# A streaming encoder layer: two norms alternating tile by tile, and the last stage as one block

## What was changed

The first block loads three tiles only; the other six are issued in the block of the first norm, behind its gain. In `norm_transpose` ScalarE and VectorE go tile by tile: VectorE subtracts tile t and then scales tile t+3. The third norm and `input_embedding` become one block: the weights come by rows of 128 (one row of blocks at a time, four buffers) and are all kept split, products are 512 columns wide, the first three half tiles are summed row by row of the weights, and each later tile is transposed between the products of the tile before it. The last tile is a group of its own in the final norm. The functions of before stand above, so most of their removed lines are left out here.

```diff
 ...
     return x_prompt[0].rearrange("(t p) d -> p t d", p=128), x_sample.rearrange("b s d -> (b s) d")
+def load_tokens(P, e, t):
+    rows_p, rows_s = token_rows(P.a["x_prompt"], P.a["x_sample"])
+    e.dma_start(P.h[:, t, :], rows_p[:, t] if t < NPT else rows_s).then_inc(P.h_in[t // 3], 16)
+
+
 def load_and_constants(P):
     nc, a = P.nc, P.a
     zeroed, made = (P.ctx.enter_context(nc.semaphore(x)) for x in ("ident_zeroed", "ident_made"))
 ...
     with nc.Block() as block:
         @block.sync
         def _(e):
-            rows_p, rows_s = token_rows(a["x_prompt"], a["x_sample"])
-            for t in range(NT):
-                e.dma_start(P.h[:, t, :], rows_p[:, t] if t < NPT else rows_s).then_inc(P.h_in[t // 3], 16)
+            for t in range(3):
+                load_tokens(P, e, t)
         @block.gpsimd
         def _(e):
 ...
             @block.sync
             def _(e):
                 e.dma_start(gbc[:], gain.rearrange("(a n) -> a n", a=1).broadcast_to([128, D])).then_inc(gain_in, 16)
+                if loading:
+                    for t in range(3, NT):
+                        load_tokens(P, e, t)
                 if beside is not None:
                     beside(e)
             @block.scalar
             def _(e):
-                def squares(i):
-                    if loading:
-                        e.wait_ge(P.h_in[i], 3 * 16)
-                    for t in range(i * 3, i * 3 + 3):
-                        if t >= 2:
-                            e.wait_ge(squared, t - 1)
-                        nc.scalar.activation(junk[:, t % 2], P.h[:, t], ACT.Square,
-                                             accum_out=stat[:, t:t + 1]).then_inc(squared, 1)
+                def squares(t):
+                    if loading and t % 3 == 0:
+                        e.wait_ge(P.h_in[t // 3], 3 * 16)
+                    if t >= 2:
+                        e.wait_ge(squared, t - 1)
+                    nc.scalar.activation(junk[:, t % 2], P.h[:, t], ACT.Square,
+                                         accum_out=stat[:, t:t + 1]).then_inc(squared, 1)
                 def root(i):
                     e.wait_ge(mean_ready, i + 1)
                     of = slice(i * 3, i * 3 + 3)
                     nc.scalar.activation(rstd[:, of], stat[:, of], ACT.Sqrt).then_inc(rooted, 1)
+                def hi(t):
+                    e.wait_ge(transposed, t + 1)
+                    nc.scalar.activation(tile_of(xhi, t), pt[:, t % 3], ACT.Copy).then_inc(hi_done, 1)
+
+                for t in range(3):
+                    squares(t)
                 root(0)
+                for t in range(3, 6):
+                    squares(t)
+                root(1)
+                for t in range(3):
+                    hi(t)
+                    squares(t + 6)
+                hi(3)
+                root(2)
+                for t in range(4, NT):
+                    hi(t)
             @block.vector
             def _(e):
 ...
                     s3 = stat[:, i * 3:i * 3 + 3]
                     nc.vector.tensor_scalar(s3, s3, 1.0 / D, EPS, ALU.mult, ALU.add).then_inc(mean_ready, 1)
+                def invert(i):
                     e.wait_ge(rooted, i + 1)
                     r3 = rstd[:, i * 3:i * 3 + 3]
                     nc.vector.reciprocal(r3, r3).then_inc(rstd_ready, 1)
+
+                def norm(t):
+                    e.wait_ge(rstd_ready, t // 3 + 1)
+                    if t >= 3:
+                        e.wait_ge(transposed, t - 2)
+                    h_t, u = P.h[:, t], t % 3
+                    parts = [(un[:, u], h_t, gbc[:])]
+                    if blocks:
+                        parts = [(un[:, u].rearrange("p (c r d) -> p r c d", c=QC, r=QR)[:, r],
+                                  *(x[:, r * QC * QD:(r + 1) * QC * QD].rearrange("p (c d) -> p c d", d=QD)
+                                    for x in (h_t, gbc[:]))) for r in range(QR)]
+                    for dst, x, g in parts:
+                        last = nc.vector.scalar_tensor_tensor(out=dst, in0=x, scalar=rstd[:, t:t + 1], in1=g,
+                                                              op0=ALU.mult, op1=ALU.mult)
+                    last.then_inc(normed, 1)
+
+                def lo(t):
+                    e.wait_ge(hi_done, t + 1)
+                    nc.vector.tensor_tensor(tile_of(xlo, t), pt[:, t % 3], tile_of(xhi, t).bitcast(F32),
+                                            ALU.subtract).then_inc(lo_done, 1)
+
+                def keep_plain(t):
+                    if plain is not None and t < GT:
+                        nc.vector.scalar_tensor_tensor(out=plain[:, t], in0=P.h[:, t], scalar=rstd[:, t:t + 1],
+                                                       in1=gbc[:], op0=ALU.mult, op1=ALU.mult)
+
+                mean(0)
+                invert(0)
+                e.wait_ge(gain_in, 16)
+                for t in range(3):
+                    norm(t)
+                mean(1)
+                for t in range(NT):
+                    lo(t)
+                    keep_plain(t)
+                    if t == 0:
+                        invert(1)
+                    if t == 3:
+                        invert(2)
+                    if t + 3 < NT:
+                        norm(t + 3)
+                    if t == 2:
+                        mean(2)
             @block.tensor
             def _(e):
+                for t in range(NT):
+                    e.wait_ge(normed, t + 1)
+                    if t >= 3:
+                        e.wait_ge(lo_done, t - 2)
+                    for k in range(KC):
+                        last = nc.tensor.transpose(pt[:, t % 3, k], un[:, t % 3, k * 128:(k + 1) * 128], P.ident[:])
+                    last.then_inc(transposed, 1)
 def three_passes(nc, out, w, x, first, last):
 ...
                 sums(NG - 1, 1, False, True)
 ...
+def input_embedding(P):
     nc, a = P.nc, P.a
+    PK = a["w_ple"].shape[1] // 128
+    NB, HALF, RAWS = KC + PK, D // 2, 4
+    ORDER = (*range(KC, NB), *range(KC))
+    GROUPS = ((0, 1, 2), (3, 4, 5), (6, 7), (8,))
     with ExitStack() as ctx:
         def sb(n, shape, d=F32):
             return ctx.enter_context(nc.sbuf_tensor(f"ie_{n}", shape, d))
         s = lambda n: ctx.enter_context(nc.semaphore(f"ie_{n}"))
+        raw = sb("raw", [128, RAWS, D])
+        whi, wlo = sb("whi", [128, NB, D], F32R), sb("wlo", [128, NB, D], F32R)
+        ptok = sb("ptok", [128, NT, PK * 128])
         phi, plo = sb("phi", [128, PK, T], F32R), sb("plo", [128, PK, T], F32R)
+        xhi, xlo = sb("xhi", [128, 2, KC, 128], F32R), sb("xlo", [128, 2, KC, 128], F32R)
+        un = sb("normed", [128, 2, D])
+        gate = sb("gate", [128, 3, HALF])
         junk = sb("squares", [128, D])
+        gple, gfin = sb("gple", [128, D]), sb("gfin", [128, D])
         stat, rstd = sb("stat", [128, NT]), sb("rstd", [128, NT])
+        fstat, frstd = sb("fstat", [128, NT]), sb("frstd", [128, NT])
+        sums = ctx.enter_context(nc.psum_tensor("ie_sums", [128, 6, 512], F32))
+        pt = ctx.enter_context(nc.psum_tensor("ie_pt", [128, KC, 128], F32))
+        gate_sum, p_sum = lambda n: sums[:, n % 3], lambda n: sums[:, 3 + n % 3]
+        p_turned = [sums[:, 2 * i:2 * i + 2].rearrange("p b c -> p (b c)")[:, 0:384 * PK]
+                    .rearrange("p (t k n) -> p k t n", k=PK, n=128) for i in range(3)]
 ...
         with nc.Block() as block:
             @block.sync
             def _(e):
+                p_rows, s_rows = token_rows(a["p_prompt"][0], a["p_sample"][0])
+                e.dma_start(ptok[:, 0:NPT], p_rows).then_inc(p_in, 16)
+                e.dma_start(ptok[:, NPT], s_rows).then_inc(p_in, 16)
+                e.dma_start(gple[:], a["g_ple"][0].rearrange("(a n) -> a n", a=1).broadcast_to([128, D])
+                            ).then_inc(gple_in, 16)
+                for i, k in enumerate(ORDER):
+                    if i >= RAWS:
+                        e.wait_ge(wlo_done, i - RAWS + 1)
+                    w, row = ("w_ple_gate", k) if k < KC else ("w_ple", k - KC)
+                    e.dma_start(raw[:, i % RAWS], a[w][0, row * 128:(row + 1) * 128]).then_inc(w_in[i % RAWS], 16)
+                e.dma_start(gfin[:], a["g_final"].rearrange("(a n) -> a n", a=1).broadcast_to([128, D])
+                            ).then_inc(gfin_in, 16)
                 yp, ys = token_rows(P.out["y_p"], P.out["y_s"])
                 for t in range(NT):
                     e.wait_ge(out_ready, t + 1)
 ...
             @block.scalar
             def _(e):
+                f = nc.scalar.activation
 ...
+                def w_hi(i):
+                    e.wait_ge(w_in[i % RAWS], (i // RAWS + 1) * 16)
+                    f(whi[:, ORDER[i]], raw[:, i % RAWS], ACT.Copy).then_inc(whi_done, 1)
+                def x_hi(t):
+                    e.wait_ge(x_t, t + 1)
+                    if t >= 2:
+                        e.wait_ge(summed, 2 * (t - 1))
```

(287 more changed lines are left out.)

13 lines of the change are left out of this document (removed).

## The computation

```python
z = rmsnorm(h, g_mix) @ w_in                 # then two recurrent mixers
h = h + cat(mixers(z)) @ w_out
h = h + peer(rmsnorm(h, g_ffn))              # top-16 of 128^2 experts, 8 heads
h = h + (p @ w_ple) * sigmoid(rmsnorm(h, g_ple) @ w_ple_gate)   # p is 256 wide
y = rmsnorm(h, g_final)
```

## Where the time went without the edit

| | |
|---|---|
| median of 3 runs | 3548.76 us (3548.75 to 3559.03) |
| the profiled execution | 3547.42 us, span 3545.7 us, mean granted clock 0.949 |
| TensorE busy | 3208.4 us (90%) |
| VectorE busy | 2721.5 us (77%) |
| ScalarE busy | 1060.0 us (30%) |
| first norm, up to the split of its last tile | 0 to 42.8 us |
| second norm | 690.9 to 728.3 us |
| last stage: norm, splits, products, final norm and stores | 3361.4 to 3545.7 us |

### Its profile

One profiled execution on the slowest core, in us unless ns is written; L12 is line 12 of the kernel. 1 busy time (PEld: TensorE's weight loads), 2 busy tenths in 40 slices (PEclk: granted clock), 3 DMA queues, 4 the chain that ended last, 5 costly groups with the idle time before them and its releaser, 6 DMA issues. The chain is left out here.

```text
span 3545.7 us, 52166 instructions
## 1 busy us (share of the span) xinstructions
PE 3208.4 (90%) x17880; PEld 2925.1 (82%) x17880; DVE 2721.5 (77%) x4971; ACT 1060.0 (30%) x1422; POOL 966.2 (27%) x796
## 2 busy tenths in 40 slices
PE   6999467889979999999999987699999999999988
PEld 6999345689979999999999977678888888888788
DVE  3000795368888999999999978489999989998853
ACT  3111553221122222345555521122222222222233
POOL 0000000000002555444444456233443333333300
PEclk9999667989989999999999999899999999999989
DMA  3322321011145999999999999799999999999711
GB/s 109 92 91 77 118 84 55 20 29 38 27 128 181 291 281 284 288 296 322 325 315 320 327 333 353 264 350 337 360 364 357 340 346 355 356 350 355 247 64 54
DMA packets 411355, 822.91 MB, mean 232 GB/s; under 512 B 40704, under 2 KB 262800, under 8 KB 403856
## 3 DMA queue, kind: packets, MB, share of 16 engines
q1 hardware_dynamic: 300688, 419.27, 36.1%
q0 software_dynamic: 110592, 402.70, 33.5%
HBM read 696.74 MB, written 125.12 MB: 232 GB/s over the span
## 5 line engine op out<-in xcount | busy, mean ns | idle before, releaser
L232 PE MATMUL ea_pa<-rest_hi,ea_uhi 128*128 128x384 f32 x2048 | 706.6, 345 | 87.3 <-DVE ea_ulo L1458 84.3
L1177 POOL DMA_INDIRECT h<-in_peer_u,ga_rows x384 | 552.6, 1439 | 703.5 <-DVE ea_acc L1585 469.4
L234 PE MATMUL ea_pa<-rest_hi,ea_ulo 128*128 128x384 f32 x2048 | 693.7, 339 | 0.0
L233 PE MATMUL ea_pa<-rest_lo,ea_uhi 128*128 128x384 f32 x2048 | 693.6, 339 | 0.0
L1177 POOL DMA_INDIRECT eo_ring<-in_peer_v,ga_rows x384 | 406.7, 1059 | 686.6 <-DVE h L1871 630.4
L1871 DVE SCALAR_TENSOR_TENSOR h<-eo_ring,eo_share,h 128x1024 f32<-128x1024 f32 x384 | 490.0, 1276 | 1.0 <-DMA eo_ring<-in_peer_v,ga_rows 1.0
L1585 DVE CUSTOM_DVE_ANT_0 h<-h,plain 128x1024 f32<-128x1024 f32 x384 | 454.1, 1217 | 44.6 <-DMA h<-in_peer_u,ga_rows 44.4
L232 PEld LDWEIGHTS ea_pa<-rest_hi,ea_uhi 128*128 128x128 f32 x2048 | 391.9, 191 | 97.9 <-issue 60.8
L233 PEld LDWEIGHTS ea_pa<-rest_lo,ea_uhi 128*128 128x128 f32 x2048 | 392.5, 192 | 0.0
L234 PEld LDWEIGHTS ea_pa<-rest_hi,ea_ulo 128*128 128x128 f32 x2048 | 391.4, 191 | 0.0
L1807 ACT ACTIVATE eo_phi<-eo_prod 128x512 fp32r<-128x512 f32 x192 | 121.6, 633 | 760.6 <-DVE eo_prod L1845 707.5
(11 more groups left out here) (319 smaller groups left out, 6191.5 us busy)
## 6 DMA issues: line engine op xcount, KB each, us to landing
ea_raw<-in_peer_u SPq DMA_DIRECT2D x512, 128.0 KB, 6.8
region<-in_peer_v SPq DMA_DIRECT2D x128, 512.0 KB, 10.4
act_scratch<-ea_stage SPq DMA_DIRECT2D x128, 384.0 KB, 5.3
w_scratch<-region SPq DMA_DIRECT2D x24, 2048.0 KB, 12.0
region<-w_scratch SPq DMA_DIRECT2D x16, 1536.0 KB, 13.4
region<-act_scratch SPq DMA_DIRECT2D x16, 1536.0 KB, 17.7
eo_wt<-w_scratch SPq DMA_DIRECT2D x16, 1536.0 KB, 14.7
eo_at<-act_scratch SPq DMA_DIRECT2D x16, 1536.0 KB, 18.5
```

Of the source, the lines that this page charges most:

```text
L232: nc.tensor.matmul(out, w[0], x[0], start=first, stop=False)
L233: nc.tensor.matmul(out, w[0], x[1], start=False, stop=False)
L234: return nc.tensor.matmul(out, w[1], x[0], start=False, stop=last)
L1177: nc.gpsimd.indirect_dma_start(out=dst, out_offset=None, in_=table, in_offset=bass.IndirectOffsetOnAxis(ap=self.rows[:, m % GT, m // GT:m ...
```

## Timing with the edit

| | before | after |
|---|---|---|
| median | 3548.76 us (3548.22 to 3559.03, 4 runs) | 3512.84 us (3508.05 to 3514.14, 4 runs) |
| profiled execution | 3547.42 us, span 3545.7 | 3512.84 us, span 3511.0 |
| instructions | 52166 | 50988 |

What follows compares the result with a forecast made beforehand. The change was taken to act in three stretches where VectorE, ScalarE and TensorE take turns, each ending in a barrier. Savings of 7 + 1 + 24.5 = 32.5 us gave 3516 us, range 3506 to 3529.

Steps and rivals of the forecast that it cites:

- The first norm: First norm: gain behind three tiles instead of nine gives about 4.4 us, the alternation another 2.5 us; sum 7 us.
- The second norm: Second norm: loads no tiles, VectorE already busy 25 of 30 us; half of its few waits go, 1 us.
- The last stage: Last stage: splits beside each other, products from about 3379.5 us, ending near 3521 against 3545.7 us: 24.5 us.
- the 90 products that run beside the splits: Last stage: first 90 of 540 products, slow at first (clock 0.55), paced by ScalarE's splits, until about 3402 us.
- the other 450 and seven transposed tiles: Last stage: remaining 450 products at 0.226 us each take 102 us, the seven turns between them 7 us.
- The end: After the last product: 10 us, as one tile is left for the last root, not three.
- The way to the slower side: Last stage: switching gaps hold TensorE's clock low, 450 products add 102 us, about 3618 us; chance of slower 0.02.

## Review

### Why the prediction held, and which term was off

The kernel went from 3548.8 to 3512.8 us; the forecast was 3516 us, in a range of 3506 to 3529. The main cause of the gain is that TensorE's products in the last stage now run while ScalarE and VectorE still split the weights and square and scale later tiles. Before, 40.0 us passed from the stage's first square to its first weight product; now 17.7 us do. With the products held back until the weights were split, and nothing else altered, the stage took 174.7 us instead of 157.1 (184.3 before), so 17.6 of its 27.2 us hang on this overlap with the splits alone. The held stage shows where the other 9.6 lie: 5.7 in its first stretch (34.3 against 40.0 us), 1.0 in the products and 2.9 in the end. What makes up the 5.7 was not taken apart.

**The first norm: 7 us forecast, 7.1 measured.** The forecast took 4.4 us from a gain that no longer waits behind nine tiles, and 2.5 from VectorE alternating between a subtraction and the scaling of a tile three ahead. The first scaling moved from 16.49 to 12.36 us, which is 4.1, and the way from there to the first product from 29.3 to 26.4, which is 2.9: one term is a little under its forecast and the other over. With the gain issued behind all tiles again the first product started at 43.9 us instead of 38.8, while the way from scaling to product stayed short at 26.8 us. The two are separate and add. That the sum is met to 0.1 us is partly luck: four more profiles with this first block have the first product at 39.3 to 39.9 us, and two with the old one at 45.7 and 45.8, so the change is worth about 6 to 7 us.

**The second norm: 1 us forecast, 1.0 measured** (37.9 to 36.9; 36.5 to 36.9 in the other kernels with this norm). VectorE is busy for 29 us of it either way, so there was little to take.

**The last stage: 24.5 us forecast, 27.2 measured.** This is the term that was mis-sized, by a tenth. The forecast had the first product 18.1 us into the stage, 22.5 us for the 90 products that run beside the splits, 109 us for the other 450 and seven transposed tiles, and 10 us for the end; measured are 17.7, 21.5, 108.3 and 9.7. All four erred the same way. The largest of these misses is the second, and it is one of mechanism: the forecast had these products slow at first and paced by ScalarE's splits, but TensorE was busy for all of the 21.49 us, so no split held it up. The products were at the lower clock (1.2 GHz, starts 0.43 us apart) for the first 1.8 us only, and 0.23 us apart after that (2.4 GHz); the granted clock over the whole stretch was 0.96. With the products held back TensorE had been idle for 16.4 us before them, and then they stayed at the lower clock for 3.8 us and the clock of the stretch was 0.92.

**Width is not the main saving.** Half as many products, each of 512 columns, look like the larger change, but with the last 450 put back to 900 of 256 columns the kernel took 3519.8 us, 7.0 more, and their stretch 115.2 us instead of 108.3. These 6.9 us are about what the seven transposed tiles between the products take (0.87 us each, 6.1 us), so the stretch of products as a whole shrank by 2.0 us only, from 131.7 to 129.8. Width pays for moving the transposes in between.

**The end: 2.9 us less** (12.6 to 9.7). With the last three tiles scaled as one group again, 12.0 us followed the last product. So 2.3 of the 2.9 come from the last tile being alone: the table load is done before the last square, and one scaling is left behind it instead of three.

**The way to the slower side did not come about.** The forecast named gaps that would hold TensorE at its lower clock over most of the last stage, for 3618 us. TensorE was busy for 108.26 of 108.27 us there, at granted clock 1.00: each tile is transposed between the two halves of the tile before and split while the second half is multiplied. The Trainium skill, in "TensorE: Matmul & The Clock Gate", Part 1, says that activity releases the throttle and idleness brings it back; the two cases above, 1.8 us at the low rate right behind transposes and 3.8 us after 16.4 idle us, agree with that.

**Nothing was given back in between.** Changing the norms alone gave 3535.5 us, the last stage alone 3522.2 us, against 3549.7; the two gains sum to 42 us where both together gave 36. Of these 42, some 2 are counted twice: with the norms alone the old last stage became 1.6 us shorter by its own norm, and the new stage replaces that. The rest lies within the intervals, which are 5 to 6 us to either side. By stages they add: the last stage alone took 157.5 us, the full change 157.1. The second norm began only 5.2 us sooner in the changed kernel's profile than before, though the first product of the input projection began 7.1 us sooner. That looks like a loss, but the kernel with only the last stage changed, whose earlier part is the old one, began its second norm 1.8 us later than the old kernel's profile did. In the eight profiles the stretch from that first product to the second norm takes from 645.1 to 648.0 us, and in the two with the old first norm 645.1 and 647.1. So the 1.9 us are of the size by which executions differ, and no loss through the change is shown.

### What to carry to other kernels

Where a stage splits or norms all of its input and then multiplies, count the microseconds up to its first product: that idle time of the bound engine is what can be won, and it is won by ordering the product loop by the rows of the weights as they become ready: 17.6 us here, against 6.9 for wider products. Feed the first scaling first: a gain that is broadcast to all partitions is needed as early as the first tiles. Issued behind nine tiles it kept VectorE waiting for 4.4 us, behind three tiles not at all, and the gain of the last stage, issued behind `p`, for 2.2 us. For changes of some 0.1 to 0.5% compare the stages in the traces, since the unchanged middle of this kernel moves by more than that.

### What the runs showed of the hardware

- The stretch from the first product of the input projection to the first square of the last stage took from 3311.2 to 3322.1 us in the eight profiles, though only its second norm was ever changed, for about 1 us: 3315.6 before, 3315.1 in the changed kernel, 3322.1 with the last stage alone changed, 3311.2 with the norms alone.
- A product costs a fixed time beside its columns. At full clock (2.4 GHz) products of 512 columns start 0.227 us apart, and those of 256 columns 0.120 us (in the kernel before, and in the changed kernel with narrow products); 256 columns more take 0.107 us, which leaves 13 ns for each product. Rows of the changed kernel:

```profile
3409.65 0.39 PE L260 MATMUL ie_sums<-ie_whi,ie_xhi 128*128 128x512 f32 x1
3409.88 0.39 PE L261 MATMUL ie_sums<-ie_wlo,ie_xhi 128*128 128x512 f32 x1
3410.11 0.39 PE L262 MATMUL ie_sums<-ie_whi,ie_xlo 128*128 128x512 f32 x1
3410.33 0.39 PE L260 MATMUL ie_sums<-ie_whi,ie_xhi 128*128 128x512 f32 x1
```

  The Trainium skill, in "TensorE: Matmul & The Clock Gate", section "Wait — 56ns, not 53.3ns?", gives about 2.5 ns beside the columns for back-to-back products at full clock. Here it is five times that; the measurement decides. Every product here loads its own weights; whether that is the cause no run here shows.
